# A hybrid transformer trunk: key scores, prompt attention and samples' softmax rearranged

## The edit

All 32 key batches are scored within the 24 projection steps; each is now 16 multiplications with an accumulator, in place, with the broadcast query read from PSUM, out of three page slots instead of two. The sums of the cached decay are moved there too. The attention loop is unrolled and double-buffered: the scores of the first head precede the samples' token rows, the scores of head h+1 stand between the turns of head h, and each block is normalized behind the next block's maximum. The samples' softmax is threaded into the first head. The convolution moves from VectorE to ScalarE (taps) and GpSimd (sums). The value pages' first four loads are issued ahead of the heads, the sample states' loads behind the last head. In the gated chunks the transposed inverse of a level is turned on TensorE and copied by ScalarE instead of being multiplied and subtracted; the last level works on a 64x64 corner. Cut to its core:

```diff
-        def load_keys(engine, store, slot, first, n):
-
-            hold(engine, prod_done, n + 1)
+        def load_keys(engine, slot, first, n):
+
+            if n >= K_SLOTS:
+                engine.wait_ge(prod_done, n + 3 - K_SLOTS)
...
+            def convolve(c):
+                pool.wait_ge(cv_tap, c + 1)
+                for shift in range(1, CONV_W):
+                    if shift > 1:
+                        await_step(pool, cv_pool, f"add{shift - 1}", c)
+                    out = PRJ[:, AB_CONV + c, shift:SEQ]
+                    cv_pool.done(pool.tensor_tensor(out, out, CONV_TILES[c % 2][shift - 1][:, shift:SEQ], ALU.add), f"add{shift}")
...
-                hold(pe, selb_ready, b + 1)
-                pe.matmul(bank(4), SELB, QTOK, start=True, stop=True).then_inc(qb_ready, 1)
+                if b == 1:
+                    pe.wait_ge(std_ready, 2)
+                if b >= 2:
+                    pe.wait_ge(prod_done, KBATCH * (b - 2) + KBATCH + 2)
+                pe.matmul(bank(Q_BANK[b % 2]), IDENT[0:DEC, b:b + 1].broadcast_to([DEC, P]), QTOK, start=True, stop=True).then_inc(qb_ready, 1)
...
+            for n in range(AB_CH - 4):
+                project_ab(n + 4, n + 4)
+                for i in batches(n + 2) if n + 2 < KEY_UNITS else ():
+                    if i > 0 and i % KBATCH == 0:
+                        broadcast_q(i // KBATCH)
+                if n == 2:
+                    pe.wait_ge(lf_in, 16 * DEC * N_PAGES)
+                    pe.wait_ge(consts_in, 48)
+                    pe.wait_ge(std_ready, 2)
+                    lf = LF[:, :, :, :].rearrange("p b g h -> p (b g h)")
+                    fs_pe.done(pe.matmul(bank(7), LATER[:, :], lf, start=True, stop=True), "later")
+                    fs_pe.done(pe.matmul(bank(5), ONES[:, :], lf, start=True, stop=True), "total")
...
+            pe.wait_ge(prod_done, KEY_BATCHES - KBATCH + 2)
+            fox_tokens(0)
+            pe.wait_ge(fs_dve.sem, fs_dve.value("addlater"))
+            for q in range(NBLK):
+                score(0, q)
...
+            for h in range(FOX_HEADS):
+                if 0 < h < FOX_HEADS - 1:
+                    fox_tokens(h + 1)
                 for q in range(NBLK):
-                    score(q)
-                for q in range(NBLK):
-                    turn(q)
-                    values(q)
-
-            pe.wait_ge(fp_dve.sem, fp_dve.value("lo", FOX_HEADS - 1))
-
-            for h in range(FOX_HEADS):
-                pe.matmul(bank(4)[:, h * DEC:(h + 1) * DEC], IDENT[:, ROW_LOGF + h:ROW_LOGF + h + 1].broadcast_to([P, P]), R[:, SEQ:TOK], start=True, stop=True)
-            pe.wait_ge(fs_dve.sem, fs_dve.value("qk"))
-            fs_pe.done(pe.matmul(bank(4)[:, NDH:2 * NDH], ONES[:, :], QKS[:, :, :].rearrange("p b h -> p (b h)"), start=True, stop=True), "snew")
-            pe.wait_ge(fs_dve.sem, fs_dve.value("mx"))
-            fs_pe.done(pe.transpose(bank(5)[0:NDH, 0:P], MX[:, :, :].rearrange("p b h -> p (b h)"), IDENT[:, :]), "turn")
-            pe.wait_ge(fs_dve.sem, fs_dve.value("dg"))
-            fs_pe.done(pe.matmul(bank(6, NDH), ONES[0:NDH, :], DG[:, :], start=True, stop=True), "max")
-            pe.wait_ge(fs_dve.sem, fs_dve.value("dn"))
-            fs_pe.done(pe.matmul(bank(7, NDH), ONES[:, :], DEN[:, :, :].rearrange("p b h -> p (b h)"), start=True, stop=True), "den")
+                    fox_turn(h, q)
+                    if h + 1 < FOX_HEADS:
+                        score(h + 1, q)
+                    if h == 0 and q == 0:
+                        pe.wait_ge(fs_dve.sem, fs_dve.value("dn"))
+                        fs_pe.done(pe.matmul(bank(6)[:, 3 * P:3 * P + NDH], ONES[:, :], DEN[:, :, :].rearrange("p b h -> p (b h)"), start=True, stop=True), "den")
+                        pe.wait_ge(fs_dve.sem, fs_dve.value("den"))
+                    fox_values(h, q)
...
                 def level_x(n, q):
                     await_step(pe, gl_act, f"t{n}{q}", p)
-                    await_step(pe, gl_dve, f"xt{n - 1}{q}", p)
-                    if n < LEVELS - 1:
-                        gl_pe.done(per_head(bank_of(q, 1), lambda h: XIT[q][:, h, :], lambda h: T1[q][:, h, :]), f"x{n}{q}")
-                    gl_pe.done(per_head(bank_of(q, 2), lambda h: T1[q][:, h, :], lambda h: XIT[q][:, h, :]), f"xt{n}{q}")
+                    if n > 1:
+                        await_step(pe, gl_act, f"xt{n - 1}{q}", p)
+                    else:
+                        await_step(pe, gl_dve, f"xt0{q}", p)
+                    gl_pe.done(per_head(bank_of(q, 1), lambda h: XIT[q][:, h, :], lambda h: T1[q][:, h, :]), f"x{n}{q}")
+
+                def level_turn(n, q):
+                    await_step(pe, gl_dve, f"x{n}{q}", p)
+                    for h in range(GDN_HEADS):
+                        ins = pe.transpose(bank(bank_of(q, 2))[:, h * P:(h + 1) * P], XI[q][:, h, :], IDENT[:, :])
+                    gl_pe.done(ins, f"xt{n}{q}")
+
+                def corner_t(q):
+                    for h in range(GDN_HEADS):
+                        ins = pe.matmul(bank(bank_of(q, 0))[HB:P, h * HB:(h + 1) * HB], AT[q][0:HB, h, HB:P], XI[q][0:HB, h, 0:HB],
+                                        start=True, stop=True)
+                    gl_pe.done(ins, f"t{LEVELS - 1}{q}")
...
+                for q in range(NBLK):
+                    fox_turned(h, q)
+                    if h + 1 < FOX_HEADS:
+                        exponent(h + 1, q)
+                    if q < NBLK - 1:
+                        conv_taps(3 * h + q)
+                await_step(act, fb_pe, "pv3", h)
+                fb_act.done(act.activation(MOH[:, h, 0:SEQ], bank(VALUE_BANK), ACT.Copy), "hi")
...
-            def key_scores(place, slot, n, b, scores):
-
-                batch, of_slot, parity = n
-                landed = 16 * KBATCH
-                hold(dve, kpage_in[slot], landed * of_slot + landed, landed)
-                hold(dve, qbr_ready, b + 1)
-                hold(dve, sum_done, batch + 1)
-                dve.tensor_tensor(PROD[place][:, :, :], KPAGES[place][:, slot, :, :],
-                                  QBR[:, parity:parity + 1, :].broadcast_to([P, KBATCH, FOX_HEADS * P]), ALU.mult).then_inc(prod_done, 1)
-                hold(dve, prod_done, batch + 3)
-                dve.tensor_reduce(scores, PROD[place][:, :, :].rearrange("p g (h d) -> p g h d", h=FOX_HEADS),
-                                  AX, ALU.add).then_inc(sum_done, 1)
+            def key_scores(i):
+
+                slot, b = i % K_SLOTS, i // KBATCH
+                dve.wait_ge(kpage_in[slot], 16 * KBATCH * (i // K_SLOTS + 1))
+                dve.wait_ge(qb_ready, b + 1)
+                for g in range(KBATCH):
+                    for h in range(FOX_HEADS):
+                        page = KPAGES[:, slot, g, h * P:(h + 1) * P]
+                        ins = dve.scalar_tensor_tensor(out=page, in0=page, scalar=1.0, in1=bank(Q_BANK[b % 2])[:, h * P:(h + 1) * P],
+                                                       op0=ALU.mult, op1=ALU.mult,
+                                                       accum_out=SC[:, b, KBATCH * (i % KBATCH) + g, h:h + 1])
+                ins.then_inc(prod_done, 1)
...
-            with dve.Fori(0, (AB_CH - 4) // 8) as i:
-                for m in range(8):
-                    take(8 * i + (m + 4), m)
-                    g = KBATCH * (m % 4)
-                    key_scores(0, m % 2, (8 * i + m, 4 * i + m // 2, m // 4), 2 * i + m // 4,
-                               SC[:, bass.ds(2 * i + m // 4, 1), g:g + KBATCH, :].rearrange("p a g h -> p (a g) h"))
+            for n in range(AB_CH - 4):
+                take(n + 4, n + 4)
+                for i in batches(n):
+                    key_scores(i)
+                if n >= 4 and n < 21:
+                    later_pages(19 - n)
...
-                for q in range(NBLK):
-                    row_max(q)
-                normalize(0)
-                normalize(1)
-                convolve(0)
-                normalize(2)
-                normalize(3)
-                keys(0)
-                convolve(1)
-                keys(1)
-                convolve(2)
-                await_step(dve, fp_act, "hi", h)
...
+            for h in range(FOX_HEADS):
+                normalize(h, 3)
+                if h + 1 < FOX_HEADS:
+                    if h > 0:
+                        fox_value_tokens(h + 1)
+                    row_max(h + 1, 0)
+                    for q in range(1, NBLK):
+                        row_max(h + 1, q)
+                        normalize(h + 1, q - 1)
+                await_step(dve, fb_act, "hi", h)
```

More of the change, by code:

```diff
@@ L301, in trunk_program, with batches @@
         qbr_at = cursor["ab"]
-        QBR = new("QBR", [P, 2, FOX_HEADS * P], area="ab")
-        SELB = SQ[0:DEC, 0:P]
+        cursor["ab"] += 4 * 2 * GDN_HEADS * P
         KBATCH = 4
-        EARLY = 6
+        KEY_UNITS = AB_CH - 4
+        KEY_BATCHES = DEC * N_PAGES // KBATCH
+        def batches(n):
```

(178 more changed lines are left out.)

253 lines of the change are left out of this document (110 added, 143 removed).

## The program it belongs to

```python
def ab_mixer(u, ...):
    fq, fk, fv, ff, gconv, gz, ga, gb = jnp.split(u @ w_in, AB_SPLITS, axis=-1)
    ...
    fo = fox_prompt(fq, fk, fv, logf)                        # 512 tokens, 4 heads
    # for the 8 sample rows instead, over 2048 cached keys each:
    fo = fox_sample(fq, fk, fv, logf, k_cache, v_cache, lf_cache, layer, page_table)
    go, conv_new, S_new = gdn_mix(gconv, gz, ga, gb, conv_prev, S0, conv_w, A_log, dt_bias, norm_g)
    y = jnp.concatenate([fo, go], axis=-1) @ w_out

# fox: softmax(q k^T * scale + cn_i - cn_j) v, cn the running sum of logf
# gdn_mix: 4-tap causal convolution, silu, l2 norms, then chunks of 128 tokens:
#     M = I + strict_lower(kb k^T * gam);  X = solve(M, [v*beta, kb*exp(gc)])
```

## Where the time went without the edit

| stretch, us | what runs | PE | DVE | ACT | POOL | clock | DMA share, GB/s |
|---|---|---|---|---|---|---|---|
| 480 to 540 | projections, keys | 57.97 | 56.09 | 2.35 | 56.64 | 1.00 | 0.80, 242 |
| 640 to 660 | attention heads | 12.14 | 18.40 | 6.21 | 0 | 0.67 | 0.38, 113 |
| 680 to 700 | attention heads | 14.44 | 18.41 | 4.97 | 0 | 0.57 | 0.28, 82 |
| 700 to 720 | attention heads | 10.36 | 18.50 | 4.82 | 0 | 0.61 | 0.17, 49 |
| 720 to 740 | samples' softmax | 5.07 | 13.97 | 11.37 | 0 | 0.50 | 0.59, 168 |
| 780 to 800 | gated delta rule | 19.12 | 13.32 | 4.56 | 7.76 | 1.00 | 0.59, 178 |

### One profiled run, no edit

How to read it: one execution, slowest core, us unless ns; L and a number is a source line. 1 busy time by engine, 2 the same in 40 slices (tenths; PEclk the granted TensorE clock), 3 DMA queues, 4 the chain that set the end, 5 groups by cost and what they waited for, 6 DMA issues and landing times.

```text
span 2683.5 us, 53449 instructions
## 1 busy us (share of the span) xinstructions
PE 2533.7 (94%) x20127; PEld 2425.6 (90%) x20127; DVE 1373.5 (51%) x1381; ACT 542.4 (20%) x806; POOL 1679.7 (63%) x711
## 2 busy tenths in 40 slices
PE   7999998996588989999999999999999989999997
PEld 7999997994366779999999999999998889999997
DVE  4444336997853365444344444356676653444433
ACT  3222101003332212222012221012322221222101
POOL 5777775980010257777777777775564547777773
PEclk9999999997689989999999999999999999999998
DMA  4333334873346632333233233323333333333331
GB/s 123 89 92 97 98 74 116 249 225 97 105 130 189 193 94 87 94 89 103 86 107 94 86 94 96 97 74 122 97 113 114 97 104 87 93 89 91 101 86 64
DMA packets 472370, 290.97 MB, mean 108 GB/s; under 512 B 32785, under 2 KB 438411, under 8 KB 472270
## 3 DMA queue, kind: packets, MB, share of 16 engines
q1 hardware_dynamic: 411894, 229.54, 29.5%
q10 hardware_dynamic: 60384, 60.15, 7.5%
HBM read 273.50 MB, written 16.23 MB: 108 GB/s over the span
## 4 chain that ended last, share of the span: by engine, by line
PE 76%; DVE 9%; issue 5%; POOL 3%; DMA 2%; ACT 2%; ACTq 1%; DVEq 1%; SPq 0%; POOLq 0%
PE ACC L758 66%; PE ACC L973 3%; POOL WLO L696 2%; DMA RAW<-in_ab_w_in 1%; POOL WHI L693 1%; PE ACC L990 1%; DVE TB L2156 1%; DVE PROD L1711 1%; DMA SSR<-in_state_ret_S 1%; DVE SSR L2073 1%; PE ACC L966 1%; PE ACC L1202 0%; DVE XL L1613 0%; PE ACC L1212 0%; PE ACC L1236 0%
## 5 line engine op out<-in xcount | busy, mean ns | idle before, releaser
L693 POOL TENSOR_TENSOR WHI<-RAW,ZERO 128x1024 fp32r<-128x1024 f32 (+1 forms) x341 | 693.8, 2035 | 636.9 <-PE ACC L758 593.3
L696 POOL TENSOR_TENSOR WLO<-RAW,WHI 128x1024 fp32r<-128x1024 f32 (+1 forms) x341 | 956.1, 2804 | 48.1
L758 PE MATMUL ACC<-XH,WHI 128*128 128x260 f32 x4032 | 823.5, 285 | 10.0 <-POOL WLO L696 5.8
L758 PE MATMUL ACC<-XH,WLO 128*128 128x260 f32 x4032 | 813.8, 284 | 0.0
L758 PE MATMUL ACC<-XL,WHI 128*128 128x260 f32 x4032 | 812.5, 283 | 0.0
L758 PEld LDWEIGHTS ACC<-XH,WHI 128*128 128x128 f32 x4032 | 624.7, 189 | 30.2 <-issue 17.6
L758 PEld LDWEIGHTS ACC<-XH,WLO 128*128 128x128 f32 x4032 | 622.9, 189 | 0.0
L758 PEld LDWEIGHTS ACC<-XL,WHI 128*128 128x128 f32 x4032 | 621.7, 189 | 0.0
L758 PE MATMUL ACC<-HH,WHI 128*128 128x260 f32 x1408 | 284.5, 283 | 1.1 <-POOL WLO L696 1.1
L758 PE MATMUL ACC<-HH,WLO 128*128 128x260 f32 x1408 | 283.4, 283 | 0.0
L758 PE MATMUL ACC<-HL,WHI 128*128 128x260 f32 x1408 | 282.8, 282 | 0.0
(11 more groups left out here) (395 smaller groups left out, 2537.4 us busy)
## 6 DMA issues: line engine op xcount, KB each, us to landing
RAW<-in_ffn_w_gu SPq DMA_DIRECT2D x176, 512.0 KB, 3.8
RAW<-in_ffn_w_down SPq DMA_DIRECT2D x64, 704.0 KB, 4.5
KPAGES<-in_cache_fox_k ACTq DMA_DIRECT2D x96, 256.0 KB, 3.1
RAW<-in_c_w_in SPq DMA_DIRECT2D x48, 512.0 KB, 3.9
VPAGES<-in_cache_fox_v SPq DMA_DIRECT2D x72, 256.0 KB, 3.1
RAW<-in_ab_w_in SPq DMA_DIRECT2D x28, 512.0 KB, 4.2
VPAGES<-in_cache_fox_v ACTq DMA_DIRECT2D x56, 256.0 KB, 3.0
KPAGES<-in_cache_fox_k SPq DMA_DIRECT2D x32, 256.0 KB, 2.8
```

The source lines that it names most:

```text
L693: pool.tensor_tensor(WHI[:, slot, 0:nk, :], RAW[:, slot, 0:nk, :], ZERO[:, :].broadcast_to([P, nk, P]), ALU.add).then_inc(hi_split, 1)
L696: pool.tensor_tensor(WLO[:, slot, 0:nk, :], RAW[:, slot, 0:nk, :], WHI[:, slot, 0:nk, :].bitcast(F32), ALU.subtract).then_inc(split, 1)
L758: ins = pe.matmul(ACC[acc][:, n, 0:HALF], w[:, slot, k, :], a[:, k0 + k, n * HALF:(n + 1) * HALF], start=first and opens, stop=final and c ...
```

## A guess before measuring

The prediction took GpSimd's weight split and VectorE to bound the projections. Projections +26, heads -37, samples' softmax less exposed silu -5 and gated chunks -10 gave -26 us, so 2667 us, range 2635 to 2695.

## On the chip

Run time went down by 2.5%.

The changed kernel takes 2625.5 us (median of 4, 2623.6 to 2627.8) against 2692.7 us: a ratio of 0.9748 with a 95% interval of 0.9731 to 0.9765. The forecast was 2667 us, 2635 to 2695.

The account below looks back on a forecast made before the run.

Parts of the forecast that it names:

- the side: Whole kernel: faster than before at chance 0.72, same 0.13, slower 0.15.
- the price of the key scores: Projections: a key batch costs 4.6 to 5.6 us on VectorE, so the stage loses 26 us.
- two clocks of the stage: Projections: GpSimd's weight split and VectorE set the pace, VectorE being busy 56.1 of 60 us.
- 42 us for heads, softmax and silu: Attention heads gain 37 us; threading in the samples' softmax, less the exposed silu, gains 5 us.
- VectorE's load of 18.5 of 20 us: Attention heads: VectorE was nearly full; eight key batches at 4.6 us and all convolutions leave it.
- 4 x 9 = 37 us: Attention heads: each of four falls from 25.4 to about 16 us, 37 us gained.
- counted as a relief: Attention heads: all convolutions leave VectorE; ScalarE takes the taps and needs about 14 us a head.
- 10 us for transposing instead of multiplying: Gated chunks: a transposed group costs 0.55 us against a product's 1.03, and the last level shrinks: 10 us gained.
- The feared case: Projections: accumulating instructions at 0.42 us make keys take 215 us; the stage loses 86, the kernel takes 2727 us.

## Review

### Why the prediction was right about the side and wrong about the time

**The main cause.** The gain of 67 us has three large parts: the keys scored wholly within the projections (25 us when this alone was done to the kernel before, 2667.4 against 2692.1 us), the gated chunks' levels (21.8 us lost with them put back), and the interleaved heads (14.7 us lost with the heads in series). All of it hangs on one choice: VectorE's accumulating instructions read the query from PSUM and do not get in GpSimd's way. With the query copied to SBUF first and nothing else changed, the last projection ended at 667.4 us instead of 599.7 us, and the kernel took 2697.9 us instead of 2625.5 us: a loss as large as the whole gain. The page "SBUF — State Buffer" of the Trainium skill (section "Who interferes with whom") says that a VectorE instruction with two SBUF inputs contends with a GpSimd instruction that reads SBUF, and that the port pair they share is an exclusive lock. The traces agree: a 0.28 us instruction lasted 2.47 us, the length of GpSimd's pass beside it.

**The failed step: the price of the key scores.** The forecast took 286 to 350 ns for each accumulating instruction and let the projections lose 26 us. They ended 4 us earlier: 30 of the 41.5 us by which the forecast missed. The duration was 281 ns, just under the lower bound, but the forecast read a duration as the cost of one in a row: independent instructions start 0.21 us apart, so a batch costs 3.4 us, not 4.6 to 5.6, and all keys about 108 us, not 146 to 178. It also priced them from instructions with a wait behind each. The trace of the kernel before had a small sign of it: the copy out of PSUM that starts at 500.88 us lasts 0.69 us, and the product behind it starts after 0.60 us. With VectorE relieved, TensorE, at 17.5 us for three weight units on the chain of waits, became the clock of the stage.

**What the prediction did not see there.** It named GpSimd's split as one of two clocks of the stage, but not that VectorE's product lengthened it: the second pass took 4.26 us beside the product of two SBUF tensors and 2.40 us beside the new instructions. The row of the product itself showed it, 3203 ns here against 2285 ns in the heads, where GpSimd was idle.

**The heads: the sum nearly right, the reason not.** Forecast were 42 us for heads, softmax and silu; 38.4 us came. The reason given was VectorE's load of 18.5 of 20 us. With the keys alone moved, a head still took 23.8 us instead of 25.5 (the forecast had read 25.4), though VectorE had lost 9.1 us of work in it. Most of the rest came with the order: with its heads put back in series the changed kernel took 14.7 us more, at a granted clock of 0.60 and 0.67 in the heads instead of 0.91 and 0.86, so the share of the order by itself stays open. Interleaved, a head takes 17.2 us, near the 16 that were forecast, but no engine is full in it: ScalarE is busy 12.9 to 13.1 us and TensorE 11.4 to 11.8 us, at a granted clock of 0.90, where the forecast had 14 and 17 us, and a TensorE at 17 us would not have fitted its own 16. The forecast's 4 x 9 = 37 us is 36 as written, and 38 from 25.4 less 16. That the sum came so near is in part luck: the order had no price of its own, and the convolution was counted the wrong way.

**The convolution, counted as a relief, was a cost.** With the prompt's convolution back on VectorE the kernel took 2614.4 us, 11.1 us less. VectorE had become empty enough to hold it, with 7.4 to 7.7 us of work in a head of 17.2. On ScalarE the taps stand in front of copies and exponents that the heads wait for (17.2 us a head, 15.8 without them), and in the last head taps and sums take turns until 689.4 us; from the last projection to the silu it was 8.2 us longer than in that run.

**The gated chunks: the mechanism was there, a wait was missed.** Forecast were 10 us for transposing instead of multiplying; the products were worth 11.6 us by the kernels' times and 15.8 us by the length of the stage, and a level of the second pair of chunks takes 6.7 us instead of 7.75. The stage gained 24.5 us, more than was forecast, because ScalarE had also stood in 3.5 us of its own load issues in front of copies that TensorE waited for, and the new order ends that: with the levels back the kernel took 2647.3 us, with the levels back and only that order mended 2637.1 us.

**The sum.** The keys alone give 25 us, interleaving 14.7, the levels 21.8; the convolution takes 11.1 back. That leaves 67.2 - (25 + 14.7 + 21.8 - 11.1) = 16.8 us, or 15.2 us when the start of the output projection is compared instead of the whole time. It goes to what was not run alone (the samples' softmax threaded into the first head, 11.4 us alone on the chain before, fewer copies on ScalarE, earlier loads) and to how the parts act on each other, since one was added to the kernel before and the others were taken from the kernel after. How it divides stays open; the interval of the keys' run alone is some 18 us wide.

The feared case, 0.42 us an instruction and 2727 us, did not come, but it was near: with the query in SBUF an instruction lasted 448 ns in the mean.

### What to carry to other kernels

Price a run of independent short instructions by the distance between starts (0.21 us here), not by the duration of one (0.28 us). When VectorE and GpSimd work side by side, look for the same instruction with two durations (3203 and 2285 ns here), and try giving VectorE one operand from PSUM. An engine that issues loads in front of a copy on the critical path is a stall, however idle that engine looks: two issues of 3.5 us cost this kernel 10.3 us.

### What the runs showed of the hardware

- With two SBUF operands VectorE took turns with GpSimd by whole instructions, and both could pay: beside products of 2.29 us GpSimd's second pass grew from 2.40 to 4.26 us and the product to 3.20 us; beside instructions of 0.28 us the pass stayed at 2.45 us and VectorE waited it out. In the rows shown the one that started later did the waiting.
- Two key instructions lasting 0.28 us each started 0.21 us apart, with the operand from PSUM and, between GpSimd's passes, with both from SBUF.
- Four page loads issued by ScalarE held it for 3.5 us. Each load instruction lasted 0.34 us; they started 1.05 us apart.
- In the projections (540 to 580 us) the DMA engines were 0.99 busy and moved 320 GB/s, and TensorE was still busy 40.0 of 40 us, although the weights of this projection took 5.5 us to land instead of 4.2 (medians).
- The mean granted clock in the heads was 0.91 and 0.86 with interleaved heads and, in the run with the heads in series, 0.60 and 0.67 in the same stretches (640 to 660 and 660 to 680 us). TensorE's busy time was about the same, 13.4 and 12.7 us of 20 in the one, 13.0 and 13.1 in the other, with 77 and 61 matmuls recorded in the one and 53 and 53 in the other. These are means of stretches between the chip's two levels, 1.2 GHz (0.50) and 2.4 GHz (1.00). What decided the clock is not shown.
